# Feed-forward entry of a hybrid decoder layer: half-width blocks ahead of the third turned norm, three of four turns copied by ScalarE, the samples' norm last

### Which function is being tuned?

```python
merged = g_a * y_a + g_b * y_b + g_c * y_c
x = x + merged @ w_merge_o
xn = rmsnorm(x, norm_ffn_w)
x = x + (silu(xn @ w_gate) * (xn @ w_up)) @ w_down
y = rmsnorm(x, norm_final_w)
```

### What does the change do?

Five edits, all between the merge and the down projection:

1. The turn of the third sub-tile (`nxn`, `nev` with j = 2) moves behind the first pair of half-width blocks, the turn of the fourth behind the second pair.
2. `NEV_ACT`: of a tile's four feed-forward turns ScalarE copies the first three, VectorE the last. Before they alternated, VectorE first.
3. In tile 3 the samples' norm (`sffn`) moves from the middle of the prompt's norms to behind the half-width blocks, its turn behind the first full block pair. SP's load of the final norm's weights waits for it.
4. In tiles 1 and 2 the first state decay (`s_dec`) moves behind the first `fg`/`fu` pair.
5. The merge waits for the eighth block of `mT` only at its eighth matmul, the down projection for the hidden blocks of each weight slab ahead of that slab.

```diff
@@ tile_order
     for j in range(4):
         o.append(("mg", t, 0, j))
-        if j and (t, j) != (NT - 1, 2):
+        if j:
             o.append(("nxm", "ffn", t, j - 1))
...
-        if j == 1 and t == NT - 1:
-            o += [("nxm", "ffn", t, 1)] + norm_rows("sffn", 0, (0,))
     o.append(("nxm", "ffn", t, 3))
-    if t in (1, 2):
-        o.append(("s_dec", 8 * (t - 1)))
-    if t == NT - 1:
-        o += norm_turn("sffn", 0, (0,))
-    o += norm_turn("ffn", t, (2,))
-    o += [(k, t, fb) for fb in range(2) for k in ("fga", "fua")] + norm_turn("ffn", t, (3,)) + [("fga", t, 2), ("fua", t, 2)]
+    for fb in range(3):
+        o += [("fga", t, fb), ("fua", t, fb)]
+        if fb < 2:
+            o += norm_turn("ffn", t, (fb + 2,))
+    if t == NT - 1:
+        o += norm_rows("sffn", 0, (0,))
     for fb in range(22):
         o += [("fg", t, fb), ("fu", t, fb)]
+        if t == NT - 1 and fb == 0:
+            o += norm_turn("sffn", 0, (0,))
+        if t in (1, 2) and fb == 0:
+            o.append(("s_dec", 8 * (t - 1)))
...
+NEV_ACT = {n: k[0] == "ffn" and k[2] < 3 or k[0] not in ("ffn", "sffn") and n % 2 == 0 for k, n in NORM_NO.items()}
...
+def nev_count(nid, act):
+    return sum(1 for n, a in NEV_ACT.items() if n <= nid and a == act)
@@ mg, dn
-                pe.wait_ge(S("mT"), (t + 1) * 8)
+                pe.wait_ge(S("mT"), t * 8 + 7)
                 bank = take(R8, step, (S("mrg"), n + 1))
                 for k in range(8):
+                    if k == 7:
+                        pe.wait_ge(S("mT"), (t + 1) * 8)
...
-                pe.wait_ge(S("hT"), (t + 1) * 22)
...
                 for q, (k0, kn) in enumerate(DSPLIT):
...
+                    pe.wait_ge(S("hT"), t * 22 + k0 + kn)
@@ SP
-                next_nrm("ffn", step[1], "nxm", NORM_NO[("ffn", step[1], 3)] + 1)
+                next_nrm("ffn", step[1], "nxm", NORM_NO[("sffn", 0, 0) if step[1] == NT - 1 else ("ffn", step[1], 3)] + 1)
```

More of the change, by code:

```diff
@@ L677, in g1_ready @@
         last = max(v for k, v in NORM_NO.items() if k[:2] == (which, t))
-        return (last + 2) // 2, (last + 1) // 2
+        return nev_count(last, True), nev_count(last, False)
     def states_out(w, k):
@@ L759, in pe_program @@
                 P = NSB if step[1][0] == "s" else 128
-                ev = S("g1d") if nid % 2 else S("g1a")
-                late = step[1] == "ffn" and step[3] >= 2
-                bank = take((6, 7) if late else R7 if step[1] in ("smix", "mem") else R8, ("n", nid), (ev, nid // 2 + 1))
+                ev = S("g1a") if NEV_ACT[nid] else S("g1d")
+                late = step[1] == "ffn" and step[3] >= 2 or step[1] == "sffn"
+                bank = take((6, 7) if late else R7 if step[1] in ("smix", "mem") else R8, ("n", nid), (ev, nev_count(nid, NEV_ACT[nid])))
                 pT = bank[:].bitcast(BF16)
@@ L1001, in pe_program @@
                 _, t, fb = step
-                pe.wait_ge(S("g1a"), (NORM_NO[("ffn", t, 1)] + 2) // 2)
-                pe.wait_ge(S("g1d"), (NORM_NO[("ffn", t, 1)] + 1) // 2)
+                pe.wait_ge(S("g1a"), nev_count(NORM_NO[("ffn", t, 1)], True))
+                pe.wait_ge(S("g1d"), nev_count(NORM_NO[("ffn", t, 1)], False))
                 up = kind == "fua"
@@ L1237, in act_program @@
                 nid = NORM_NO[step[1:]]
-                if nid % 2:
+                if not NEV_ACT[nid]:
                     continue
@@ L1573, in dve_program @@
                 nid = NORM_NO[step[1:]]
-                if nid % 2 == 0:
+                if NEV_ACT[nid]:
                     continue
```

### Where does the old version spend its time?

How to read it: one execution, slowest core, us unless ns; L and a number is a source line. 1 busy time by engine, 2 the same in 40 slices (tenths; PEclk the granted TensorE clock), 3 DMA queues, 4 the chain that set the end, 5 groups by cost and what they waited for, 6 DMA issues and landing times.

```text
span 2028.7 us, 37209 instructions; the slowest of 8 cores (2000.6 to 2028.7 us)
## 1 busy us (share of the span) xinstructions
PE 1864.9 (92%) x12258; PEld 933.5 (46%) x12258; DVE 985.1 (49%) x2208; ACT 901.7 (44%) x2042; POOL 429.8 (21%) x570
## 2 busy tenths in 40 slices
PE   4999989878889999988999999998999999999998
PEld 2544544343444554434444454444444445554543
DVE  4347786132234787523425488724334468743212
ACT  4445664023245666313517576513425567532211
POOL 0013342000000443203310144302221063310000
PEclk9999999989999999999999999999999999999999
DMA  8687668999879787988975455587985333265453
GB/s 190 113 193 160 135 139 187 187 215 186 183 183 219 176 199 172 222 222 214 258 195 181 123 143 141 146 219 197 248 220 209 117 106 109 91 183 145 117 135 100
DMA packets 63178, 348.97 MB, mean 172 GB/s; under 512 B 7136, under 2 KB 8800, under 8 KB 36864
## 3 DMA queue, kind: packets, MB, share of 16 engines
q0 software_dynamic: 27968, 161.30, 43.7%
q1 hardware_dynamic: 35024, 185.29, 26.6%
HBM read 405.18 MB, written 69.56 MB: 234 GB/s over the span
## 4 chain that ended last, share of the span: by engine, by line
PE 70%; DMA 15%; DVE 5%; issue 5%; ACT 4%; POOL 0%; DVEq 0%; ACTq 0%; SPq 0%; POOLq 0%
PE ps L739 35%; DMA WR<-wpk 10%; PE ps L1035 5%; PE ps L969 5%; PE ps L831 4%; PE ps L986 4%; DMA wsc<-WR 3%; PE ps L813 3%; PE ps L744 1%; PE ps L858 1%; PE ps L856 1%; PE ps L996 1%; PE ps L909 1%; ACT yb L1227 1%; DMA YN<-x_prompt 1%
## 5 line engine op out<-in xcount | busy, mean ns | idle before, releaser
L739 PE MATMUL ps<-G,WR 128*128 128x512 bf16 (+1 forms) x4160 | 938.4, 376 | 44.2 <-DMA WR<-wpk 35.8
L739 PEld LDWEIGHTS ps<-G,WR 128*128 128x128 bf16 x4160 | 398.4, 99 | 461.1 <-issue 84.7
L1931 POOL DMA_DIRECT2D WR<-wpk x115 | 63.7, 554 | 851.5 <-PE ps L744 244.4
L1520 DVE SCALAR_TENSOR_TENSOR sA<-sA,ps 128x512 f32<-128x512 f32 x96 | 66.0, 687 | 238.8 <-PE ps L986 148.8
L1514 DVE TENSOR_TENSOR HB<-sA,ps 128x512 bf16<-128x512 f32 x88 | 60.1, 687 | 246.1 <-PE ps L739 186.5
L1320 ACT ACTIVATE Ltt<-ps,nbi 128x128 bf16<-128x128 f32 x512 | 146.5, 375 | 53.3 <-PE ps L858 52.7
L1035 PE MATMUL ps<-WR,HB 128*128 128x512 bf16 x704 | 157.2, 384 | 10.7 <-DMA WR<-wpk 6.7
L1429 ACT ACTIVATE sA<-ps 128x512 f32<-128x512 f32 x88 | 52.1, 597 | 184.9 <-PE ps L739 184.7
L969 PE MATMUL ps<-G,WR 128*128 128x512 bf16 x512 | 120.9, 379 | 5.2 <-DVE G L1754 4.6
L831 PE MATMUL ps<-WR,G 128*128 128x512 bf16 x512 | 119.4, 383 | 3.1 <-DVE PTt L1514 3.1
L986 PE MATMUL ps<-YN,WR 128*128 128x512 bf16 x512 | 117.7, 383 | 0.0
(11 more groups left out here) (258 smaller groups left out, 2812.8 us busy)
## 6 DMA issues: line engine op xcount, KB each, us to landing
WR<-wpk POOLq DMA_DIRECT2D x73, 1024.0 KB, 12.2
WR<-wsc SPq DMA_DIRECT2D x71, 1024.0 KB, 6.5
wsc<-WR SPq DMA_DIRECT2D x27, 1024.0 KB, 10.7
WR<-wpk POOLq DMA_DIRECT2D x32, 768.0 KB, 9.2
WR<-wsc SPq DMA_DIRECT2D x32, 768.0 KB, 5.5
G<-st_ssmT POOLq DMA_DIRECT2D x12, 1024.0 KB, 13.2
sssmT<-G POOLq DMA_DIRECT2D x12, 1024.0 KB, 10.3
wsc<-WR SPq DMA_DIRECT2D x12, 768.0 KB, 5.6
```

Source lines behind the costliest of these rows:

```text
L739: ins = pe.eng.matmul(bank[:, t0:t0 + cn], w3[:, k, c0:c0 + 128], G1[:, k, t0:t0 + cn], start=k == 0, stop=k == 7)
L1520: return dve.eng.scalar_tensor_tensor(out=out, in0=in0, scalar=scalar, in1=in1, op0=op0, op1=op1)
L1931: eng.dma_start(out=WR[i % NSLOT][:, 0:n], in_=src).then_inc(loaded(i)[0], 16)
```

### What were the times without the change?

| | |
|---|---|
| time of three runs | 2018.63 us median (2017.82 to 2019.33) |
| the profiled execution's own time | 2030.3 us |
| its span on the slowest core (core 1) | 2028.7 us, clock 0.978 of 2.4 GHz |
| spans of the eight cores | 2000.6 to 2028.7 us |
| busy: TensorE, VectorE, ScalarE, POOL | 92%, 49%, 44%, 21% |
| DMA | 348.97 MB moved, mean 172 GB/s |

### What did the forecast say?

TensorE was taken as the bound (70% of the chain that ended last, DMA 15%). Terms summed to -18.9 us on core 1 and -13.0 on core 2, then slowest: a 13.3 us gain, 2018.6 to 2005.3 us, range 1998.5 to 2012.0.

### Faster or slower?

About level: a run takes 0.47% less time than it did.

| | before | after |
|---|---|---|
| median time | 2019.81 us (22 runs) | 2009.83 us (22 runs) |
| ratio of the times | | 0.9953, 95% interval 0.9939 to 0.9967 |
| span of the profiled execution | 2028.7 us (core 1) | 2015.5 us (core 0) |
| spans of the eight cores | 2000.6 to 2028.7 us | 1989.5 to 2015.5 us |

The change made the kernel faster by 9.5 us (6.7 to 12.3), where 13.3 was predicted. A second timing of it, beside the last experiments, gave 0.9957 (0.9939 to 0.9975). The medians are over all executions, the ratios and the microseconds worked out from them over those in the faster of the chip's two states alone.

The account below looks back on a forecast made before the run.

Parts of the forecast that it names:

- A: Tile 3's feed-forward entry, second turn to third half-width pair: moving the samples' norm out gains 8.3 us.
- B: Tiles 1 and 2: loading `gu` 2 ahead of the decay gains 10.6 us on core 1, 4.7 on core 2.
- C: Half-width blocks ahead of the third turn: tile 1 loses 0.45 us plus 2.75 for low clock, tile 2 gains 0.6.
- D: Merge waiting later for block 8 of `mT`: credited 0, with 4.9 us as the other bound.
- E: Down projection waiting by blocks of each slab: gain 2.6 us, none in tile 0; bounds 0 and 4.0.
- the second rival: Tiles 1 and 2: `gu` 1 lands late with `gu` 2 in flight, third pair stands; 2026.0 us, chance 0.05.
- The rule on queues: DMA engines serve queues in turn: `gu` 1 lands about 927.7, third pair waits 1.6 us, time 2006.9 us.
- Core 2 ends last: After the change core 2, not core 1, is slowest: span 2015.4 us against core 1's 2009.8.
- Rival 1: Loads, not TensorE, pace tiles 1 and 2; block 4's stall returns at a later slab; 2010.3 us, chance 0.12.
- the prediction's line between 2.25 us (full clock) and 2.65 us (low clock): TensorE idle before tile 1's first half-width block, 2.3 to 2.9 us: low clock assumed to follow, priced at 2.75 us.

Follow-up runs that it names:

- x3: Kernel before with only the later waits: merge for `mT`'s eighth block at its eighth matmul, down projection by weight slabs; 0.9977, -4.6 us.
- x11: Kernel before with only the down projection waiting for hidden blocks slab by slab, the merge still waiting for all of `mT`; 0.9980, -4.0 us.
- x1: Kernel before with only the load of `gu` 2 put ahead of the first state decay in tiles 1 and 2; 1.0016, +3.2 us.
- x10: Kernel before with only `gu` 2's load ahead of the first state decay, and held until `gu` 1 has landed; 0.9972, -5.7 us.
- x5: The whole change, with the load of `gu` 2 held in tiles 1 and 2 until `gu` 1 has landed; 0.9935, -13.2 us against before.
- x9: The whole change, with `gu` 2's load held until `gu` 1 has landed and the third state's load behind `gu` 0's; 0.9911, -18.0 us against before.
- x7: The change with the first decay back ahead of `gu` 2's load and the third state's load moved behind `gu` 0's; 0.9938 of before.

### Why was the prediction right, and where it was not?

The time fell as forecast and the measured ratio puts it inside the range; 13.3 us were predicted and 9.5 measured. That it came so near is in part luck. Measured alone, A gave 3.7 us less than its term in the sum, and B cost 3.2 where 4.7 were counted as gained; the turns (C) came out 4.8 better than their term and the waits (D, E) 2.0 better, which hid more than half of that.

- **A, -8.3: right in its place, too large in the time.** The stretch that was costed fell by 8.62 us on core 1 in the change. Alone the edit measured -4.6, and 8.3 lies outside its interval: the samples' norm behind the half-width blocks was not wholly covered (0.92 us of wait behind the first full pair), and the 5.3 us of the traces lie within the interval (2.4 to 6.9).
- **B, -10.6 on core 1 and -4.7 on core 2: the step that failed.** Its first half held: `gu` 2 is issued right behind the last merge product, and block 4 waits nowhere in tiles 1 and 2. "All 10.6 us are gained" did not hold: the edit alone measured +3.2, and taking it out of the change cost nothing. What the runs showed in its place is the second rival in a smaller size: in the change `gu` 2, in flight beside `gu` 1, stretches `gu` 1's load, on core 1 from 7.5 to 14.4 us, and 7 of 16 third pairs wait for it. I had read the queue's order rightly (`gu` 2 behind `gu` 0) and priced the collision at nothing, since `gu` 1 "has 1.6 us in hand". What I had not seen is the condition: `gu` 1 is stretched in the entries in which `gu` 0 lands late, and edit 5, which lets the merge start earlier against the same loads, brings more entries there (`gu` 0 landed 1.5 us after the last merge product in the mean over the 16 entries of before, 2.9 in x3 and 3.4 in the change). With the load held, the same edit measured -5.7 us, near the 4.7 that I had for the slowest core.
- **The rule on queues** was nearer. The Trainium skill, page "DMA: Bandwidth & Descriptors", section "Queues, rings and completion order", has a DMA engine take turns between its queues; the estimate by it was that the third pair waits 1.6 us. The trace agrees in the sign and shows more, 2.16 us on core 1 and 3.71 on core 0. From 916 to 922 it shows no even turns either: 115 packets of POOL's queue against 23 of SP's. How the 16 engines shared them out is not shown, so why the last 0.08 MB took so long stays open.
- **C, +2.6: right in kind in tile 1** (the first block waits for `gu` 0, and runs slowly after an idle time of 4.13 us: 16 half-width matmuls in 3.41 us where 1.91 is full speed). Tile 2 does the same, which I had excluded. Edits 1 and 2 alone nevertheless measured -2.2, with 0 at the edge of the interval: what they won, and where, is not shown.
- **D, 0: right.** 0.6 us between x3 and x11, with waits that only move.
- **E, -2.6: too small.** It measured 4.0 (1.6 to 6.5), the upper bound; tile 0, which I had left out, may count, but the interval doesn't tell.
- **Core 2 ends last: wrong.** It was core 0, and core 2 was among the earliest (1992.3 us). One profiled execution doesn't tell which core the time is taken from.
- **Rival 1** (DMA paces the tiles) is excluded for the change by the stretch from 948 to 1018, in which TensorE no longer waits; loads do set its pace at the entry, through `gu` 0 and `gu` 1.

Open: x1 and x10 differ by 8.9 us in time and by only 1.6 us in the table's *entry* of the profiled executions (tile 1 and 2 together, means over cores); their means over cores differ by +1.3 against -1.9 us, each to its own before. The time counts the slowest core, and in x1's profile that was the one core whose third pair waited for `gu` 1, but that this is the whole of it isn't shown.

### What carries over to other kernels?

A load that is issued earlier is not free because its slot and the DMA engines look idle on average: ask which load in flight is the next one needed, and start the other behind its landing. In a queue, what stands ahead of the urgent transfer counts as much: moving the state's load from ahead of `gu` 0 was worth 4.8 us between x5 and x9 by the middle values, whose intervals overlap, and 4.2 us in the table's *entry*. A kernel whose cores vary by 20 us needs stages compared over all cores and edits timed one by one; a change that is faster as a whole can still carry a part that costs.

### What did the runs show of the hardware?

- What a later load on another queue does to an earlier one depends on what else is in flight. `gu` 1 (1024 KB, SP's queue) and `gu` 2 (1024 KB, POOL's queue, issued 2.7 us later) landed at nearly the same time on core 1 of the change, 14.4 and 12.8 us after their issues; there `gu` 0, ahead of `gu` 2 in POOL's queue, had landed only at about 914.3, 3.4 us after `gu` 2's issue. In x1 on core 1, where `gu` 0 landed 1.1 us after `gu` 2's issue, `gu` 1 took 6.7 us with `gu` 2 the same 2.7 us behind it. And with `gu` 2 held (x5) it took no more than 10.3 us, though `gu` 0 landed up to 5.8 us after the last merge product, as late as in the change (5.7).
- The length of an idle time alone doesn't tell whether TensorE comes out of it at its lower clock (1.2 GHz). After 3.71 us (clock 0.50 from 926 to 928 on core 0 of the change), 4.13, and 2.54 us (x1) the matmuls were slow, after 2.16 and 1.27 us they were not; but in x7 16 full-width ones took 5.30 us instead of 3.63 after only 1.67 (clock 0.50 from 1455 to 1457). The same 2.24 us in the same place of before, tile 2, had both outcomes, on core 0 and on core 2:

```profile
1386.16 0.61 PE L766 MATMUL ps<-cstb,Ltt 128*128 128x128 bf16 x8 [2.24 <-DVE Ltt L1520]
1386.60 3.66 PE L739 MATMUL ps<-G,WR 128*128 128x256 bf16 x32
```

```profile
1400.14 0.61 PE L766 MATMUL ps<-cstb,Ltt 128*128 128x128 bf16 x8 [2.24 <-DVE Ltt L1520]
1400.59 5.32 PE L739 MATMUL ps<-G,WR 128*128 128x256 bf16 x32
```

So the prediction's line between 2.25 us (full clock) and 2.65 us (low clock), on which the price in C rested, is not a line.
